# A hybrid attention, convolution and expert step: first loads in order of need, the last channel group's products behind the scores, and a new order on VectorE

**Profiler page.** The page is one execution under the profiler, slowest core; times in us unless marked ns, Lnnn a source line. Parts: engine busy times, 40 slices in busy tenths (PEclk is TensorE's granted clock), DMA queues, the critical chain, the costliest instruction groups (busy, mean ns, idle before and its releaser), DMA issues.

```text
span 1136.2 us, 13405 instructions
## 1 busy us (share of the span) xinstructions
PE 1050.4 (92%) x4868; PEld 407.9 (36%) x4869; DVE 271.1 (24%) x719; ACT 162.3 (14%) x314; POOL 49.7 (4%) x88
## 2 busy tenths in 40 slices
PE   4996998999999899999988999999988999999996
PEld 4764454333333333333323323333322333333332
DVE  2899654111111111111111100111111111111112
ACT  3006322111111111111111010111111111111112
POOL 0100000000000000000000000000000000000000
PEclk9997999999999999999999999999998999999999
DMA  9836446999999969999999999999999999999994
GB/s 309 240 136 236 166 167 233 417 426 427 429 427 426 426 253 430 426 429 426 426 429 426 429 427 427 427 428 428 427 428 427 427 418 401 425 428 428 429 426 197
DMA packets 44173, 430.03 MB, mean 378 GB/s; under 512 B 6287, under 2 KB 13863, under 8 KB 19556
## 3 DMA queue, kind: packets, MB, share of 16 engines
q1 hardware_dynamic: 40684, 421.24, 89.4%
q0 software_dynamic: 3328, 8.17, 1.9%
q10 hardware_dynamic: 144, 0.39, 0.1%
HBM read 430.43 MB, written 4.62 MB: 383 GB/s over the span
## 4 chain that ended last, share of the span: by engine, by line
PE 42%; DMA 39%; issue 1%; ACT 1%; DVE 0%; SPq 0%; POOLq 0%
DMA W<-in_w_dram 35%; PE PS L944 19%; PE PS L965 17%; DMA WB<-in_w_dram 4%; PE PS L645 3%; PE PS L641 2%; PE PS L936 1%; PE PS L634 1%; ACT XT L584 1%; PE PS L956 0%; DMA X<-h_rows,stab 0%; DVE WA L1322 0%; SPq L305 0%; SPq L299 0%; ACT WA L597 0%
## 5 line engine op out<-in xcount | busy, mean ns | idle before, releaser
L965 PE MATMUL PS<-W,XT 128*64 128x512 f32 x1056 | 255.2, 627 | 44.9 <-DMA W<-in_w_dram 40.4
L944 PE MATMUL PS<-WB,X 128*64 128x512 f32 x1088 | 237.7, 594 | 2.4 <-DMA WB<-in_w_dram 2.4
L944 PE MATMUL PS<-WA,X 128*64 128x512 f32 x1024 | 223.7, 594 | 2.0 <-DMA WA<-in_w_dram 2.0
L1296 DVE TENSOR_SCALAR X<-PS 128x512 f32<-128x512 f32 x33 | 22.8, 692 | 592.0 <-PE PS L944 592.0
L965 PEld LDWEIGHTS PS<-W,XT 128*64 128x64 f32 x1056 | 76.7, 143 | 175.7 <-issue 127.8
L944 PEld LDWEIGHTS PS<-WB,X 128*64 128x64 f32 x1088 | 76.4, 137 | 162.5 <-issue 157.7
L944 PEld LDWEIGHTS PS<-WA,X 128*64 128x64 f32 x1024 | 71.9, 137 | 152.6 <-issue 148.9
L581 ACT ACTIVATE X<-X 128x512 f32<-128x512 f32 x33 | 20.8, 630 | 464.0 <-DVE X L1296 464.0
L1285 DVE TENSOR_TENSOR X<-PS,par 128x512 f32<-128x512 f32 x34 | 23.5, 692 | 195.5 <-PE PS L634 195.5
L645 PE MATMUL PS<-XT 64*128 64x512 f32 x272 | 67.8, 616 | 0.0
L588 ACT COPY XT<-PS 128x512 f32<-128x512 f32 x33 | 19.4, 587 | 308.6 <-PE PS L965 308.6
(11 more groups left out here) (232 smaller groups left out, 564.2 us busy)
## 6 DMA issues: line engine op xcount, KB each, us to landing
WA<-in_w_dram SPq DMA_DIRECT2D x64, 2048.0 KB, 25.7
WB<-in_w_dram SPq DMA_DIRECT2D x64, 2048.0 KB, 25.6
W<-in_w_dram SPq DMA_DIRECT2D x64, 2048.0 KB, 23.4
WB<-in_w_in_dram SPq DMA_DIRECT2D x5, 1024.0 KB, 12.0
WB<-in_w_in_dram SPq DMA_DIRECT2D x1, 2048.0 KB, 14.5
W<-in_w_out_dram SPq DMA_DIRECT2D x2, 1024.0 KB, 9.8
W<-in_w_out_dram SPq DMA_DIRECT2D x1, 2048.0 KB, 7.8
h_rows<-M POOLq DMA_DIRECT2D x3, 512.0 KB, 3.0
```

The source lines that it names most:

```text
L944: last = mm(PS[64 * n:64 * n + 64, s, :], xTe[:, o:o + SLOTS], w1buf[u][:, c, q:q + 512], start=False, stop=(c == 3 and k == 1))
L965: last = mm(PS[64 * n:64 * n + 64, MIX, :], hT[:, s, h, :], w2buf[:, 4 * h + s, 512 * n:512 * n + 512], start=(s == 0 and h == 0), stop=(s ...
```

**Timings so far.**

- time, median of 3 runs: 1137.92 us (1137.02 to 1138.4)
- the profiled execution: 1138.04 us, its span 1136.2 us
- TensorE (PE) busy: 1050.4 us, 92%
- VectorE (DVE) busy: 271.1 us, 24%
- ScalarE (ACT) busy: 162.3 us, 14%
- HBM read and written: 430.43 MB and 4.62 MB, 383 GB/s over the span
- mean granted TensorE clock: 0.978

**Computes.**

```python
q, k, v, u, g = split_in(rms_norm(x) @ w_in)              # widths 512, 128, 128, 512, 512
att = window_attention(rotary(q), rotary(k), v, sinks)    # window 128, 8 heads, 2 key heads
a = u * sigmoid(g)                                        # conv branch, 512 channels
y = silu(layer_norm(depthwise_conv31(concat(state, a)) + b))
x = x + concat(att, y) @ w_out
h = rms_norm(x)
top = top_k(h @ router_w + router_b, 4)                   # of 32 experts
x = x + sum(gate_e * (clamped_swiglu(h @ w1[e] + b1[e]) @ w2[e] + b2[e]))
out = rms_norm(x)                                         # and the new caches
```

**Change tried.**

- Loads: x comes in three pieces with a semaphore each, then the constants, the convolution's weights and state, and w_in in pieces by rows instead of columns; the small rows move to ScalarE's queue.
- Start: VectorE squares one of the three tiles of x, ScalarE scales one; the convolution's weights and state are turned behind x instead of ahead of it. Five products whose results nobody reads are added on TensorE.
- Up and gate of the fourth channel group move from their place ahead of keys and values to behind the scores; their sigmoid stands behind the last exponentials. The new convolution state is turned later too, and the second expert's first weights are loaded after this group.
- VectorE's order of taps, rotations, scores and shares is new. More of the taps stand behind the scores: the fourth group's 31 taps are all last.
- TensorE multiplies the sample tokens' attention with w_out before it finishes the mean, and counts the ranks before it copies the residual.
- The slots' one-hot table is in another buffer and is made ahead of the wait for the residual.

```diff
+            for i in range(2):
+                sp.dma_start(X[:, i, :], x_prompt[0, P * i:P * i + P, :]).then_inc(x_in[i], 16)
+            sp.dma_start(X[0:64, 2, :], x_sample.rearrange("b t n -> (b t) n")).then_inc(x_in[2], 16)
+            sp.dma_start(C[:, :], consts[:, 0:C_N]).then_inc(consts_in, 16)
+            for t0, t1 in ((0, 16), (16, TAPS)):
+                sp.dma_start(cw_rows[t0:t1, :], conv_w[0, t0:t1, :]).then_inc(st_in, 16)
+            sp.dma_start(st_rows, state_conv[0].rearrange("b t n -> (b t) n").rearrange("(q p) n -> p q n", q=2)).then_inc(st_in, 16)
+            for c in range(4):
+                sp.dma_start(win[:, 2 * c:2 * c + 2, 768:1792], win_v[:, 2 * c:2 * c + 2, 768:1792]).then_inc(ug_in[c], 16)
+            for c in range(2):
+                sp.dma_start(win[:, 4 * c:4 * c + 4, 0:768], win_v[:, 4 * c:4 * c + 4, 0:768]).then_inc(qkv_in, 16)
...
             load_w1(sp, 0, 0, range(2))
 
-            sp.wait_ge(S["q_done"], 4)
-            load_w1(sp, 1, 1, range(3))
-
             sp.wait_ge(S["krot_ok"], 1)
             for n, (dst_p, dst_s) in enumerate(((nk_p, nk_sv), (nv_p, nv_sv))):
                 sp.dma_start(dst_p[0, 0].rearrange("w h d -> w (h d)"), kv[:, 1, P * n:P * n + P]).then_inc(new_out, 16)
                 for b in range(NB):
                     sp.dma_start(dst_s[b, W - NS:W, :], kv[NS * b:NS * b + NS, 2, P * n:P * n + P]).then_inc(new_out, 16)
+
+            sp.wait_ge(S["q_done"], 4)
+            sp.wait_ge(S["ug_done"], CJ)
+            load_w1(sp, 1, 1, range(3))
...
+            for dst, src in rows:
+                act.dma_start(dst, src).then_inc(rows_in, 16)
+
+            act.wait_ge(S["pads"], 2)
+            act.activation(idle, eps, ACT.Sqrt)
+            for n, i in enumerate((0, 2)):
+                act.wait_ge(x_in[i], 16)
                 act.activation(XTf[:, 0:1024], X[:, i, :], ACT.Square, accum_out=ssq[:, i:i + 1]).then_inc(S["ssq_ok"], 1)
-                act.wait_ge(S["ssq_ok"], i + 1)
+                act.wait_ge(S["ssq_ok"], n + 1)
             act.wait_ge(S["var_ok"], 1)
             act.activation(std, var, ACT.Sqrt).then_inc(S["std_ok"], 1)
+            act.wait_ge(S["rstd_ok"], 1)
+            act.activation(xn[:, 2, :], X[:, 2, :], ACT.Copy, scale=rstd[:, 2:3]).then_inc(S["xna_ok"], 1)
 
             act.wait_ge(S["early_tp"], 1)
             act.copy(par[:, :], PS[:, 7, 0:28]).then_inc(S["par_ok"], 1)
-            act.copy(cwT[:, :, :], PS[:, 7, 32:32 + CJ * TAPS].rearrange("p (j t) -> p j t", j=CJ)).then_inc(S["par_ok"], 1)
-            for j in range(CJ):
-                act.copy(aS[:, j, :, 0:CTX],
-                         PS[:, 5 + j // 2, 256 * (j % 2):256 * (j % 2) + 240].rearrange("p (b t) -> p b t", b=NB))\
-                    .then_inc(S["st_ok"], 1)
-
-            act.wait_ge(S["par_ok"], 2)
+
+            act.wait_ge(S["par_ok"], 1)
             for k in range(1, KD, 2):
                 act.wait_ge(S["xt_tp"], k + 1)
                 act.activation(XT[:, k, :], PS[:, k, 0:TPAD], ACT.Copy, scale=par[:, k:k + 1]).then_inc(S["xt_a"], 1)
-
+            act.wait_ge(S["st_tp"], 1)
+            act.copy(cwT[:, :, :], PS[:, 4, 0:CJ * TAPS].rearrange("p (j t) -> p j t", j=CJ)).then_inc(S["par_ok"], 1)
             for j in range(CJ):
+                act.copy(aS[:, j, :, 0:CTX],
+                         PS[:, 2 + j // 2, 256 * (j % 2):256 * (j % 2) + 240].rearrange("p (b t) -> p b t", b=NB))\
+                    .then_inc(S["st_ok"], 1)
...
             exps(3)
             norms(1)
-            turned(0, 1)
             exps(4)
-            turned(1, 2)
             exps(5)
+            act.wait_ge(S["ug_done"], CJ)
+            act.wait_ge(S["a_ok"], CJ - 2)
+            act.activation(sg[:, 1, :], PS[:, UG[3][1], 0:TOK], ACT.Sigmoid).then_inc(S["sg_ok"], 1)
+            turned(0, 2)
...
+            pe.wait_ge(x_in[0], 16)
+            for _ in range(3):
+                mm(PS[:, 7, :], X[:, 0, 0:P], X[:, 0, 0:512], start=True, stop=True)
             pe.wait_ge(consts_in, 16)
-            pe.wait_ge(rows_in, 16 * 8)
+            pe.wait_ge(rows_in, 16 * 6)
             tp(PS[:, 7, 0:20], par_rows, ident[0:20, 0:20])
             for k in range(2):
-                tp(PS[:, 7, 20 + 4 * k:24 + 4 * k], gain_rows[:, k::2], ident[0:4, 0:4])
+                last = tp(PS[:, 7, 20 + 4 * k:24 + 4 * k], gain_rows[:, k::2], ident[0:4, 0:4])
+            last.then_inc(S["early_tp"], 1)
+            for _ in range(2):
+                mm(PS[:, 6, :], X[:, 0, 0:P], X[:, 0, 0:512], start=True, stop=True)
+
+            pe.wait_ge(S["xn_ok"], 2)
+            pe.wait_ge(S["xna_ok"], 1)
+            for k in range(KD):
+                if k == 7:
+                    pe.wait_ge(S["par_ok"], 1)
+                for i in range(NT):
+                    last = tp(PS[:, k, P * i:P * i + P], xn[:, i, P * k:P * k + P], ident)
+                last.then_inc(S["xt_tp"], 1)
+
+            pe.wait_ge(st_in, 16 * 3)
+            pe.wait_ge(S["xt_v"], 3)
+            pe.wait_ge(S["xt_a"], 2)
             for j in range(CJ):
-                tp(PS[:, 7, 32 + TAPS * j:32 + TAPS * (j + 1)], cw_rows[:, P * j:P * j + P], ident[0:TAPS, 0:TAPS])
+                tp(PS[:, 4, TAPS * j:TAPS * (j + 1)], cw_rows[:, P * j:P * j + P], ident[0:TAPS, 0:TAPS])
             for j in range(CJ):
                 for q in range(2):
                     o = 256 * (j % 2) + 120 * q
-                    last = tp(PS[:, 5 + j // 2, o:o + 120], st_rows[:, q, P * j:P * j + P], ident[0:120, 0:120])
-            last.then_inc(S["early_tp"], 1)
-
-            pe.wait_ge(S["xn_ok"], NT)
-            for k in range(KD):
-                if k == 4:
-                    pe.wait_ge(S["st_ok"], CJ)
-                    pe.wait_ge(S["par_ok"], 2)
-                for i in range(NT):
-                    last = tp(PS[:, k, P * i:P * i + P], xn[:, i, P * k:P * k + P], ident)
-                last.then_inc(S["xt_tp"], 1)
+                    last = tp(PS[:, 2 + j // 2, o:o + 120], st_rows[:, q, P * j:P * j + P], ident[0:120, 0:120])
+            last.then_inc(S["st_tp"], 1)
+
+            def up_and_gate(j, k):
+
+                for n, o in enumerate((768, 1280)):
+                    last = mm(PS[:, UG[j][n], 0:TOK], win[:, k, o + P * j:o + P * j + P], XT[:, k, 0:TOK],
+                              start=(k == 0), stop=(k == KD - 1))
+                return last
 
             pe.wait_ge(S["xt_v"], KD // 2)
             pe.wait_ge(S["xt_a"], KD // 2)
-            for j in range(CJ):
-                if j % 2 == 0:
-                    pe.wait_ge(ug_in[j // 2], 32)
-                for n, o in enumerate((768, 1280)):
-                    for k in range(KD):
-                        last = mm(PS[:, 2 * j + n, 0:TOK], win[:, k, o + P * j:o + P * j + P], XT[:, k, 0:TOK],
-                                  start=(k == 0), stop=(k == KD - 1))
+            for j in range(CJ - 1):
+                if j == 1:
+                    pe.wait_ge(S["st_ok"], CJ)
+                for k in range(KD):
+                    if j == 0 and k % 2 == 0:
+                        pe.wait_ge(ug_in[k // 2], 16)
+                    last = up_and_gate(j, k)
...
+            pe.wait_ge(S["s_evac"], 2)
+            for k in range(KD):
+                last = up_and_gate(CJ - 1, k)
+            last.then_inc(S["ug_done"], 1)
+
+            def conv_state():
+
+                pe.wait_ge(S["s_evac"], 4)
+                for j in range(CJ):
+                    last = tp(PS[0:CTX, 5, P * j:P * j + P], aP[:, j, PROMPT:PROMPT + CTX], ident)
+                last.then_inc(S["ct_tp"], 1)
+                pe.wait_ge(S["an_ok"], CJ)
+                for j in range(CJ):
+                    last = tp(PS[0:64, 6, P * j:P * j + P], a_new[:, j, :], ident)
+                last.then_inc(S["ct_tp"], 1)
...
+            pe.wait_ge(S["a_ok"], CJ)
             for n in range(2):
...
             out_projection(0, range(G))
+            pe.wait_ge(S["o_ok"], 4)
+            sample_projection(range(G))
             mean([CJ - 1]).then_inc(S["ln1"], 1)
+            pe.wait_ge(S["ct_ok"], 2)
             pe.wait_ge(S["o_ok"], 2)
             out_projection(1, range(G), [0])
             for j in range(CJ):
                 pe.wait_ge(S["sq_ok"], j + 1)
                 mm(PS[:, 0, 0:TOK], ones, sg[:, j % 2, :], start=(j == 0), stop=(j == CJ - 1)).then_inc(S["ln2"], 1)
             out_projection(1, range(G), [1])
-            pe.wait_ge(S["o_ok"], 4)
-            sample_projection(range(G))
...
-            residual(0)
             pe.wait_ge(S["m_ok"], 2)
             mm(PS[:, 0, E * NT:E * (NT + 1)], ones, Mm[:, ORDER[-1], :], start=False, stop=False, skip_group_check=True)
             mm(PS[:, 0, 0:E * NT], C[:, C_UP:C_UP + P], Mm[:, :, :].rearrange("p i e -> p (i e)"), start=False, stop=True,
                skip_group_check=True).then_inc(S["rk_done"], 1)
 
+            residual(0)
             residual(1).then_inc(S["res_done"], 1)
```

(131 more changed lines are left out.)

7 lines of the change are left out of this document (removed).

**Predicted.** Expert loop bound by weight DMA (427 GB/s), TensorE's queue ahead of it; 4.4 us at the products behind the mean plus most of 0.89 us for ranks gave 5.2 us: 1132.8 us, range 1129.5 to 1136.8.

**After the run.** The kernel now needs 0.77% less time.

The changed kernel takes 1129.01 us (median, 1127.66 to 1131.13) beside 1137.76 us of the kernel before: a ratio of 0.9923, 95% interval 0.9908 to 0.9938, so 8.7 us less. The profiled execution took 1127.66 us, the lowest of these times, with a span of 1125.8 us (before 1138.04 and 1136.2 us); its trace therefore shows 10.4 us, 1.7 us more than the medians do.

The account below looks back on a forecast made before the run.

Parts of the forecast that it names:

- The end follows the start of the expert loop: Expert loop from about 199 us: bound by its weights at some 427 GB/s, untouched, so earlier gains or losses pass undiminished.
- The products begin about 4 us sooner, with the state behind x and the squares shared out: TensorE's start: up and gate products, then at 22.25 us after a 14.12 us wait for state, begin about 4 us sooner.
- The late sigmoid and the turned state take 5 us back in the attention: Heads' turns on TensorE: waiting for the sigmoid and turning the state cost 5 us of 12.5, leaving about 7.5 us.
- The sample products ahead of the mean take most of the lead there, and part comes back behind it: Around TensorE's mean: sample products ahead leave it 2.8 us sooner; the next products, no longer followed by them, 4.4 us sooner.
- VectorE's later taps still end in time: VectorE ahead of the mean: with 5.16 us of slack and taps starting about 4 us sooner, later taps should fit.
- The case feared most: Strongest contrary case: 43 taps behind the scores and waits for the gate end taps some 6 us later; 1141 us.
- Counting the ranks first takes off most of 0.89 us: Ahead of the residual: counting ranks first removes most of the 0.89 us that VectorE waited.
- hid a group of 8.7 us behind the scores: TensorE's softmax wait: one channel group, 8.7 us, moved behind the scores fills 7.05 us; scores come some 12.5 us sooner.

**Why the gain was larger than predicted.**

The main cause of the measured 8.7 us is the sooner start (loads in order of need, squares shared out, the convolution's state turned behind x, five unread products). In the trace TensorE's first up and gate product begins 7.5 us sooner (22.25 to 14.79 us), and the first block of the expert loop 10.3 us sooner (193.63 to 183.34 us). The loop behind it took 942.6 and 942.5 us, so what is gained ahead of it passes to the end. With the start of before and only the rest of the change (the new order), the time did not move (1137.77 beside 1137.43 us, ratio 0.9992 to 1.0013). With the new start alone it fell by 3.8 us (1133.6 beside 1137.43 us, 95% interval 1.0 to 5.7 us), and with the new start and unread products that fill TensorE's wait in the softmax by 5.7 us (1132.04 beside 1137.71 us, 4.3 to 8.2 us); the whole change beside this last kernel took 7.3 us off. So without the new start nothing was gained, and with it most of the gain is there; but what the start and the order gave each by itself does not add up to the whole.

Point by point, as the prediction put it ("lead" is by how much sooner the changed kernel reaches a point than the kernel before):

- *The end follows the start of the expert loop.* Right, by the two lengths above. In five of six further traces 942.2 to 943.4 us passed behind that point; with the new start alone it was 944.9 us, where the first block was slow.
- *The products begin about 4 us sooner, with the state behind x and the squares shared out.* This is the step that failed: the size was wrong, and one part was not in it. The products began 7.5 us sooner in one trace and 6.5 us in another. The turns of x began 5.8 us sooner (16.63 to 10.84 us), since x was scaled sooner (the last scaling ended at 14.74 us, now at 10.64 us) and the state no longer stood ahead of it. Moving the state alone gave little: TensorE then waited 4.59 us for the scaled x, the products began 1.0 us sooner, and the time was 1136.75 us (ratio 0.9977 to 1.0008). No run shares out the squares alone. The other 1.7 us lie between the start of the turns and the first product (5.62 us, now 3.95 us), of which the prediction says nothing: the 24 transposes took 2.78 us, not 4.91 us. The five unread products have a part in that: without them the turns took 4.65 us, the products began 5.1 us sooner, and the whole change still took 6.9 us off (1130.57 beside 1137.43 us), which by the intervals is not told apart from the time with them.
- *The late sigmoid and the turned state take 5 us back in the attention.* Mis-sized: from the cached keys to the first mean the lead fell from 15.9 to 13.3 us, by 2.6 us, although TensorE did wait 4.58 us for the fourth group's gate. The turns of the first heads, which stood 3.2 us apart while ScalarE was still at the shares, now follow each other at once.
- *The sample products ahead of the mean take most of the lead there, and part comes back behind it.* Right: 4.5 us lost (13.3 to 8.7), 1.5 us won back (8.7 to 10.2), where 4.7 and 1.6 us were forecast. (The forecast's own 148.1 less 143.6 us is 4.5 us, not 4.4 us.) TensorE now waits 2.78 us for the last SiLU.
- *VectorE's later taps still end in time.* Right: 2.05 us to spare ahead of the mean. The case feared most, taps that end some 6 us later and a time of 1141 us, did not come: the last tap ended 5.5 us sooner (129.24 to 123.73 us). (The 43 taps of that case are those behind the last shares; behind the last scores stand 48.)
- *Counting the ranks first takes off most of 0.89 us.* Mis-sized: VectorE went on with the count 10.9 us sooner than before (178.64 to 167.72 us), but the slot table came only 10.5 us sooner (186.41 to 175.90 us) and the first expert block 10.3 us, 0.1 us more than the lead at the convolution's products. ScalarE's one-hot rows now wait for the residual copies behind the count (its idle ahead of them ended with TensorE's line 907), and the stretch from 165 to 172 us, in which those ran, was granted a clock of 0.76.

The two terms that were too small, 3.5 us of the start and 2.4 us of the attention, less 0.7 us of the ranks, are 5.2 us; between the forecast sum of 5.2 us and the trace's 10.3 us lie 5.1 us. The medians show less, 8.7 and 7.3 us.

The move that the change is named for hid a group of 8.7 us behind the scores. In the trace it made the lead 8.4 us longer up to the cached keys (7.5 to 15.9 us). Of this 2.6 us went in the attention, where TensorE now waits 4.58 us for the gate, and 3.1 us around the mean, where the sample products now stand ahead and TensorE waits 2.78 us for the SiLU. The new order as a whole, with the sample products and the ranks, shortened the way from the first product to the expert loop from 171.4 to 168.6 and 169.1 us in the two traces of the change. No run has the move without the rest of the order.

What stays open: why the new start, with nothing else, measured only 3.8 us, and the new order, with nothing else, nothing. One trace of the new start alone shows how a lead can be lost: of 5.8 us that it still had at the heads' turns, most went where TensorE was busy at a granted clock of 0.57, at 118 to 126 us (six products of the mean 3.57 us, not 1.88 us) and at 190 to 198 us (64 products of the first expert 16.48 us, not 13.95 us). The change without its unread products lost some 3 us in one trace in the same way (3.44 us, not 1.88 us, and 5.18 us, not 3.65 us), and the order alone 1.3 us (4.99 us, not 3.65 us). That the other executions lost theirs so was not shown. Not run either was the kernel before with its softmax wait filled and nothing else, so how much of the 5.7 us belongs to the filling is not known.

**What to carry to other kernels.**

When several things hold up the first large block of products, price each by what would end the wait next: here taking the state out of the way alone gave 1.0 us of the 7.5, since TensorE then waited for the scaled x. Hidden work counts only by what is shorter behind it, so follow a lead over the kernel before from point to point (here 7.5 us at the first product, then 15.9, 13.3, 8.7, 10.2, and 10.3 us at the expert loop) instead of adding up the waits that are filled. And compare the mean time of one instruction, not only idle time: TensorE was "busy" in the slow turns of x, and in the trace without the five products with no reader they took 1.9 us longer. Such products can also cost: with the new start and the filled softmax wait two of them ran for 3.55 us and held up the turns for 1.6 us after x was ready.

**What the hardware showed that was not expected.**

TensorE's first work ran slower without the profile saying so. Instructions of the turns of x, before and after (min/median/max ns):

```profile
L668 PE MATMUL PS<-C,WA x24: 272/421/421, 16.6 to 21.3; 128*128 128x128 f32 x24
```

```profile
L671 PE MATMUL PS<-C,WA x24: 272/272/273, 10.8 to 13.4; 128*128 128x128 f32 x24
```

The granted clock reads 1.00 in both stretches, yet the same transpose takes 421 ns where TensorE had only just begun, and 272 ns where it had been at work from 4.04 us. Earlier products are not the only way to the faster turns: with the new order alone, which has the start of before, they had a median of 273 ns and took 3.40 us, not 4.91 us. The Trainium skill, page "TensorE: Matmul & The Clock Gate", section "What's actually happening", says of the clock that "the default state is throttled, and activity releases the throttle"; the durations agree, and the clock's column does not show it at the start of an execution.

After a gap the column does show it. The kernel before, behind its 7.05 us of waiting in the softmax:

```profile
100.00:112.00 12.00, 4.98 (x13) 2.06 (x13) 11.41 (x33) 9.47 (x38) 0.00 (x0) 0.50 0.28 72
```

0.50 of 2.4 GHz is the lower level, 1.2 GHz. The changed kernel, with the fourth group in that place, was granted 0.83 from 95 to 105 us in one trace and 0.73 in the other. With the new start and that wait filled by unread products the clock stayed at 1.00 from 80 to 170 us. The Trainium skill, on the same page, section "HAM oscillation — how this bites in real kernels", tells of the engine falling back after a wait between bursts of products, and these rows agree. The stretches at a clock of 0.57, at 118 and 190 us with the new start alone, came while TensorE was busy; no row shows what brought them.

The start itself differed from one execution to the next: with the same loads the constants let TensorE go on at 8.64 us in one trace of the changed kernel and at 9.58 us in the other, and the products began at 14.79 and 15.74 us. The same start in the old order had them at 10.35 us, and at 10.00 us with the softmax wait filled, and began its products at 16.51 and 17.86 us.
